# Attention rows scaled by ScalarE out of PSUM and gated by GpSimd, in a hybrid decoder layer

**Trace summary.** One profiled execution on the slowest core, in us unless ns is written; L12 is line 12 of the kernel. 1 busy time (PEld: TensorE's weight loads), 2 busy tenths in 40 slices (PEclk: granted clock), 3 DMA queues, 4 the chain that ended last, 5 costly groups with the idle time before them and its releaser, 6 DMA issues.

```text
span 748.3 us, 13815 instructions; the slowest of 8 cores (738.2 to 748.3 us)
## 1 busy us (share of the span) xinstructions
PE 620.6 (83%) x4109; PEld 308.5 (41%) x4180; DVE 551.6 (74%) x1413; ACT 329.3 (44%) x525; POOL 287.4 (38%) x188
## 2 busy tenths in 40 slices
PE   0155764999799999998999889999999999999963
PEld 0022321444344544454445434444444544444431
DVE  1001353778598898899899648987888998899987
ACT  0040214336444664444447435745644654445431
POOL 4001022244254444444456104444444444455442
PEclk9997877999899999999899979999999999999987
DMA  8999996569473333323535676562262223223231
GB/s 167 188 181 175 190 256 156 130 174 147 84 207 78 87 110 92 79 81 97 201 109 142 195 241 185 131 193 78 69 199 79 78 78 78 79 78 99 79 93 56
DMA packets 67225, 97.67 MB, mean 131 GB/s; under 512 B 43808, under 2 KB 49184, under 8 KB 64576
## 3 DMA queue, kind: packets, MB, share of 16 engines
q1 hardware_dynamic: 60352, 81.58, 39.9%
q0 software_dynamic: 6800, 15.21, 13.1%
HBM read 79.99 MB, written 24.38 MB: 139 GB/s over the span
## 4 chain that ended last, share of the span: by engine, by line
PE 51%; DVE 14%; DMA 10%; another core or an unknown queue 10%; issue 7%; ACT 4%; SPq 2%; DVEq 1%; POOLq 0%; ACTq 0%
PE ps L309 26%; PE ps L345 10%; PE ps L326 6%; DMA xt<-wout 3%; DMA mixT<-mixed 2%; PE ps L333 2%; DMA tabt<-tabs 2%; ACT Eb L692 2%; DVE rA L774 2%; DVE sg L789 2%; PE ps L371 2%; DMA srs<-xT_s 1%; DVE Sst L960 1%; DVE rc L811 1%
## 5 line engine op out<-in xcount | busy, mean ns | idle before, releaser
L345 PE MATMUL ps<-wog,mixT 128*128 128x512 bf16 x525 | 127.2, 397 | 17.3 <-DVE gS L976 10.5
L1048 POOL TENSOR_TENSOR qkr<-rA,rB 128x1024 bf16<-128x1024 f32 x33 | 83.2, 2522 | 109.1 <-DVE rB L782 109.1
L1029 POOL TENSOR_TENSOR ot<-ot,lnb_bc 128x1024 f32<-128x1024 f32 x32 | 75.6, 2363 | 95.7 <-ACT ot L666 54.7
L1035 POOL TENSOR_TENSOR scr<-scr,smalls_s 128x1 f32<-128x1 f32 x33 | 45.6, 1383 | 148.9 <-DVE scr L847 146.8
L345 PEld LDWEIGHTS ps<-wog,mixT 128*128 128x128 bf16 x528 | 53.0, 101 | 84.7 <-issue 27.8
L326 PE MATMUL ps<-hT,wsb_q 128*128 128x512 bf16 x242 | 62.5, 406 | 8.9 <-ACT hT L607 7.0
L309 PE MATMUL ps<-wsb_vr,hT 128*128 128x512 bf16 x261 | 64.2, 389 | 5.5 <-DMA wsb_vr<-w_vr 5.1
L309 PE MATMUL ps<-wsb_gr,hT 128*128 128x512 bf16 x261 | 64.1, 390 | 3.9 <-DMA wsb_gr<-w_gr 3.6
L697 ACT ACTIVATE Eb<-ps 128x1024 bf16<-128x1024 f32 x30 | 30.7, 1024 | 76.9 <-PE ps L371 76.9
L309 PE MATMUL ps<-wsb_kr,hT 128*128 128x512 bf16 x250 | 62.9, 394 | 1.9 <-DMA wsb_kr<-w_kr 1.0
L774 DVE TENSOR_TENSOR rA<-ps,tabt 128x1024 f32<-128x1024 f32 x33 | 39.9, 1209 | 31.9 <-PE ps L309 22.8
(11 more groups left out here) (147 smaller groups left out, 1106.5 us busy)
## 6 DMA issues: line engine op xcount, KB each, us to landing
xT_s<-xT SPq DMA_DIRECT2D x8, 2048.0 KB, 9.4
xt<-xp SPq DMA_DIRECT2D x32, 512.0 KB, 4.3
yp<-ot SPq DMA_DIRECT2D x31, 512.0 KB, 3.1
tabt<-tabs SPq DMA_DIRECT2D x33, 128.0 KB, 3.9
wog<-wada POOLq DMA_DIRECT2D x2, 1024.0 KB, 16.7
sld<-wada POOLq DMA_DIRECT2D x2, 1024.0 KB, 43.5
cch<-wada POOLq DMA_DIRECT2D x2, 1024.0 KB, 50.0
sld<-srT SPq DMA_DIRECT2D x8, 256.0 KB, 4.7
```

The lines of the kernel that those rows point to most:

```text
L345: ins = e.matmul(bank(2 + nh), mixT[:, kc, :], wog[:, kc, nh * 512:(nh + 1) * 512], start=kc == 0, stop=kc == 7)
L1029: e.tensor_tensor(o, o, lnb_bc[:], ALU.add).then_inc(p_yout, 1)
L1035: e.tensor_tensor(rsl, vpl, smalls[:, 16:17], ALU.pow).then_inc(p_rsl, 1)
L1048: e.tensor_tensor(qkr[:].rearrange("p h d -> p (h d)"), rA[:], rB[:], ALU.add).then_inc(p_qk, 1)
```

**Old kernel.**

| what | value |
|---|---|
| time, median of 3 runs | 752.68 us (748.42 to 752.93) |
| profiled execution | 749.86 us, span of its slowest core 748.3 us (cores 738.2 to 748.3 us) |
| mean granted TensorE clock of that core | 0.950 |
| TensorE matmul busy | 620.6 us (83%) |
| VectorE busy | 551.6 us (74%) |
| ScalarE busy | 329.3 us (44%) |
| GpSimd busy | 287.4 us (38%) |
| chain that ended last | TensorE 51%, VectorE 14%, DMA 10%, another core or an unknown queue 10%, issue 7%, ScalarE 4% |

**Reference program.**

```python
h = x * (1.0 + scale[:, None, :]) + shift[:, None, :]      # cond = silu(c) @ w_ada + b_ada
z = h @ w_in            # q_a, k_a, v_a, g_a, q_r, k_r, v_r, g_r
# group A: windowed attention, 8 query heads of 64, 2 key heads, with learned sinks
p = jnp.exp(s - m)
p = p / (p.sum(-1, keepdims=True) + jnp.exp(sink - m))
o_a = jnp.einsum('bnhgqk,bnkhd->bnqhgd', p.astype(v.dtype), v)
# group B: chunkwise retention, 4 heads of 128, then GroupNorm
o_r = ((o_r - mu) * lax.rsqrt(var + GN_EPS)).reshape(B, T, D_RET).astype(x.dtype) * gn_w
mixed = jnp.concatenate([o_a * jax.nn.silu(g_a), o_r * jax.nn.silu(g_r)], axis=-1)
y = mixed @ w_out
r = (DEEPNORM_ALPHA * x + gate[:, None, :] * y).astype(jnp.float32)
return layer_norm(r) * ln_w + ln_b
```

**Modification.** VectorE keeps the sink sum and the reciprocal. The rows of each head are now scaled by ScalarE, eight activations of 128x64 with the reciprocal as scale, out of PSUM into `attn` (float32, the first half of the buffer `rB` that the rotation also uses); GpSimd then multiplies `attn` by the gates in one operation of 128x512 into `mixed`. ScalarE does its part after `scale_groups` and ahead of the tile's modulation, GpSimd ahead of LayerNorm's power. It waits for the rotation's addition of tile u+1, which still reads `rB`. The last tile keeps the eight fused operations on VectorE.

```diff
+    attn = rB[:, 0:512]
+    oview = ps[:, 2048:3072].rearrange("p (k c) -> p k c", k=2)[:, :, 0:260].rearrange("p k (g c) -> p k g c", c=65)
...
         def chunk_in_four(u):
             todo = TSLOT.get(u, [])
             if len(todo) > 1:
-                e.wait_ge(v_mixA, at(u))
+                e.wait_ge(a_att, at(u))
                 project_T(*todo[1], 4)
...
                 if u > 0:
-                    e.wait_ge(v_mixA, u)
+                    e.wait_ge(a_att, u)
                 scores(u, "c", t_Sc)
...
+        def attention_scale(u):
+            e.wait_ge(t_o, at(u))
+            e.wait_ge(v_rden, at(u))
+            e.wait_ge(p_qk, at(u + 1))
+            for hd in range(8):
+                ins = e.activation(out=attn[:, hd * 64:hd * 64 + 64], in_=oview[:, hd // 4, hd % 4, 0:64], func=AF.Copy,
+                                   scale=rden[:, hd:hd + 1])
+            ins.then_inc(a_att, 1)
...
                 scale_groups(u)
+                if nxt:
+                    attention_scale(u)
                 for g, k0, k1 in HSLOT.get(u, []):
                     modulate(g, k0, k1)
...
+                    if it == 14:
+                        attention_scale(u)
...
         def rotate_sin(u):
+            if u > 1:
+                e.wait_ge(p_mixA, u - 1)
...
             if u >= 2:
-                e.wait_ge(v_mixA, u - 1)
+                e.wait_ge(p_mixA, u - 1)
                 e.wait_ge(v_gc, u - 1)
...
             if u > 0:
-                e.wait_ge(v_mixA, u)
-            step(e.tensor_tensor(d3, view[:, :, :, 64], s3, ALU.add))
+                e.wait_ge(a_att, u)
+            step(e.tensor_tensor(d3, oview[:, :, :, 64], s3, ALU.add))
             after_steps()
-            step(e.reciprocal(rden, den))
-            after_steps()
-            if u > 0:
-                e.wait_ge(d_mt, 16 * u)
+            e.reciprocal(rden, den).then_inc(v_rden, 1)
+
+        def attention_apply(u):
+            e.wait_ge(v_rden, at(u))
+            e.wait_ge(d_mt, 16 * u)
             for hd in range(8):
-                ins = e.scalar_tensor_tensor(mixed[:, hd * 64:hd * 64 + 64], view[:, hd // 4, hd % 4, 0:64], rden[:, hd:hd + 1],
+                ins = e.scalar_tensor_tensor(mixed[:, hd * 64:hd * 64 + 64], oview[:, hd // 4, hd % 4, 0:64], rden[:, hd:hd + 1],
                                              sg[:, u % 2, hd * 64:hd * 64 + 64], ALU.mult, ALU.mult)
             ins.then_inc(v_mixA, 1)
...
                 if u == U - 1:
                     attention_finish(u)
+                    attention_apply(u)
                     gate_out(u - 1)
...
+        def attention_gate(u):
+            e.wait_ge(a_att, at(u))
+            e.wait_ge(v_sg, at(u))
+            if u > 0:
+                e.wait_ge(d_mt, 16 * u)
+            e.tensor_tensor(mixed[:, 0:512], attn, sg[:, u % 2, 0:512], ALU.mult).then_inc(p_mixA, 1)
...
                 if nxt:
                     rotate_add(u + 1)
                     decay_keys(u + 1)
+                    attention_gate(u)
                 if u > 0:
                     row_rstd(u - 1)
...
         def turn_mixed(u):
-            e.wait_ge(v_mixA, at(u))
+            e.wait_ge(p_mixA, at(u))
             e.wait_ge(a_mixR, at(u))
```

More of the change, by code:

```diff
@@ L286, in build_program @@
         "t_Sn t_Scc t_oT t_dSs t_us")
-    (a_ct, a_esink, a_hT, a_T, a_kf, a_vf, a_vr, a_va, a_tg, a_Ec, a_Ep, a_Sbf, a_mixR, a_mixT, a_qkrT, a_on,
+    (a_ct, a_esink, a_hT, a_T, a_kf, a_vf, a_vr, a_va, a_tg, a_Ec, a_Ep, a_Sbf, a_att, a_mixR, a_mixT, a_qkrT, a_on,
      a_En, a_Ecc, a_Sbs, a_oT, a_uT) = sems(
-        "a_ct a_esink a_hT a_T a_kf a_vf a_vr a_va a_tg a_Ec a_Ep a_Sbf a_mixR a_mixT a_qkrT a_on "
+        "a_ct a_esink a_hT a_T a_kf a_vf a_vr a_va a_tg a_Ec a_Ep a_Sbf a_att a_mixR a_mixT a_qkrT a_on "
         "a_En a_Ecc a_Sbs a_oT a_uT")
-    (v_scT, v_scG, v_cond, v_g0, v_g1, v_gS, v_gnwf, v_wo, v_hTs, v_P, v_gy0, v_gy, v_lnr, v_Ec, v_Ep, v_S, v_vpe, v_rot, v_gc, v_mixA, v_vpl,
+    (v_scT, v_scG, v_cond, v_g0, v_g1, v_gS, v_gnwf, v_wo, v_hTs, v_P, v_gy0, v_gy, v_lnr, v_Ec, v_Ep, v_S, v_vpe, v_rot, v_gc, v_rden, v_mixA, v_vpl,
      v_sg, v_lnc, v_En, v_Ecc, v_Snw, v_last, v_step) = sems(
-        "v_scT v_scG v_cond v_g0 v_g1 v_gS v_gnwf v_wo v_hTs v_P v_gy0 v_gy v_lnr v_Ec v_Ep v_S v_vpe v_rot v_gc v_mixA v_vpl "
+        "v_scT v_scG v_cond v_g0 v_g1 v_gS v_gnwf v_wo v_hTs v_P v_gy0 v_gy v_lnr v_Ec v_Ep v_S v_vpe v_rot v_gc v_rden v_mixA v_vpl "
         "v_sg v_lnc v_En v_Ecc v_Snw v_last v_step")
-    p_ones, p_qk, p_ks, p_rstd, p_rsl, p_vm4, p_yout = sems("p_ones p_qk p_ks p_rstd p_rsl p_vm4 p_yout")
+    p_ones, p_qk, p_ks, p_rstd, p_rsl, p_vm4, p_mixA, p_yout = sems("p_ones p_qk p_ks p_rstd p_rsl p_vm4 p_mixA p_yout")
     def pe_program(e):
@@ L336, in mixed_transposes @@
         def mixed_transposes(u):
-            e.wait_ge(v_mixA, at(u))
+            e.wait_ge(v_mixA, 1)
             e.wait_ge(a_mixR, at(u))
@@ L855, in attention_finish @@
         def attention_finish(u):
-            view = banks(4).rearrange("p (k c) -> p k c", k=2)[:, :, 0:260].rearrange("p k (g c) -> p k g c", c=65)
             d3 = den.rearrange("p (k g) -> p k g", k=2)
```

**Estimate beforehand.** TensorE's matmul chain was taken to bound tiles with extra TensorE work, VectorE the plain tiles. Losses of +21 us from ScalarE's order less a 10.5 us gain gave about +10 us: 761 us, 749 to 771 us in 8 of 10 cases.

**Outcome.** Slower: a run takes 2.5% more time than it did.

The changed kernel takes 770.4 us (median), the kernel before 751.4 us; the ratio of their runs is 1.0247, with a 95% interval of 1.0207 to 1.0287. One of its four executions took 834.5 us in a slower state that every kernel here falls into at times, and all ratios go by the other executions alone (769.0 us at the median for the changed kernel). The profiled execution took 771.82 us, and the span of its slowest core is 770.3 us (cores 761.5 to 770.3 us), with a mean granted TensorE clock of 0.933 where it was 0.950.

The account below looks back on a forecast made before the run.

Parts of the forecast that it names:

- gain in tiles paced by VectorE: In about seven plain tiles, nearly all of the 1.63 us a tile taken from VectorE comes back: 7 x 1.5 = -10.5 us.
- tiles 3, 7, 20 and 24: Modulation queues behind the attention scaling, so the score matrix starts 1.6 us later in each: 4 x 1.6 = +6 us.
- tiles 4, 8, 21 and 25, each with the tile behind it: Plain tiles with modulation: they lose their gain and about 1.2 us more, +5 us.
- tiles 1, 15 and 18, each with the tile behind it: Delay by the later modulation: tile 15, with 5.74 us of modulation, +4.5, tile 18 +3.5, tile 1 perhaps +2 us.
- The mechanism of the loss: On ScalarE in tile 7: scaling 255.8 to 257.9, modulation to 260.8, copies to 262.4; score matrix +1.6 us from 260.87.
- What was rightly left out: Gated rows reach the transposing DMA some 2 us later; slack of several us before the next output projection, counted as nothing.

**Why the prediction was right, and where its terms were off.**

**The main cause.** The change is slower because it puts ScalarE's scaling, which must wait for TensorE's attention sums and VectorE's reciprocal, ahead of the modulation, which waits for nothing of this tile. ScalarE works in program order, so in eleven of 33 tiles the modulation (four operations in 2.9 us, or eight in 5.7) moves from time in which ScalarE was idle to behind the scaling, and the copy of the transposed queries and keys behind it comes late. TensorE waited 25.9 us for that copy, 1.3 us before the change. With the same work on the same engines and only the modulation put first the kernel took 732.9 us in place of 770.4 and was 2.1% faster than the kernel before (95% interval 1.4 to 2.9%); with the kernel before made to modulate late and nothing else changed the ratio was 1.040. The Trainium skill, "Perfetto Trace Analysis", section on the Tensor Engine's timeline, calls VectorE, ScalarE and GpSimd "strict FIFO"; the traces agree, as ScalarE idled 2.93 us ahead of the scaling in tile 8 while the modulation, which runs in just that time when it stands first, stood behind it.

**How good the forecast was.** The prediction said 761 us, slower by about 10 us, in a range up to 771 us. The kernel took 770.4 us, 19.0 us more than the kernel before: the direction was right, the size was about half, and the range held by 0.6 us. Up to the start of the last tile the terms compare like this, measured by when VectorE starts each tile's retention weights, at the median of the eight cores, less the same in the kernel before:

| term | forecast, us | measured, us |
|---|---|---|
| gain in tiles paced by VectorE | -10.5 | -10.2 |
| tiles 3, 7, 20 and 24 | +6 | +1.8 |
| tiles 4, 8, 21 and 25, each with the tile behind it | +5 | +9.5 |
| tiles 1, 15 and 18, each with the tile behind it | +10 | +18.6 |
| up to the start of tile 1 | none | +2.2 |
| sum | +10.5 | +21.9 |
| of this, TensorE's clock | none | +8.8 |

**The gain in the tiles paced by VectorE was right.** The prediction took 1.5 us in each of seven plain tiles (no extra work for TensorE or ScalarE), 10.5 us in all. Tiles 10 to 14, 17 and 27 to 31 gained 4.7 + 1.2 + 4.3 = 10.2 us, 9.5 of them in the seven tiles that were named. In tiles 14, 17 and 30 it was 1.2 us of the 1.63 freed. The rest went to a neighbour. In the plain tile 13 of the changed kernel (GpSimd and VectorE, timeline):

```profile
372.19 2.56 POOL L1067 TENSOR_TENSOR qkr<-rA,rB 128x1024 bf16<-128x1024 f32 x1 [2.40 <-DVE rB L800]
...
374.19 1.63 DVE L851 SCALAR_TENSOR_TENSOR ot<-xt,ot 128x1024 f32<-128x1024 f32 x1
...
374.95 1.78 POOL L1084 TENSOR_TENSOR ks_b<-qkr,smalls_s 128x512 bf16<-128x512 bf16 x1 [0.20 <-POOL qkr L1067]
```

Before, the fused multiplications stood between the reciprocal and the residual's addition, which began 1.7 us behind the reciprocal, when GpSimd's rotation addition was over, and took 1.22 us in this tile. Now it begins 0.04 us behind the reciprocal, while the rotation addition still runs for 0.56 us, and takes 1.63 us. Where the rotation addition ended within 0.06 us of the reciprocal, as in tile 8, the residual's addition kept its 1.23 us.

**The mechanism of the loss was right.** The prediction said that the modulation would queue behind the scaling and delay the copy and the score matrix: 1.6 us in tile 7. There the gap, TensorE's wait for the copy ahead of the score matrix, is 0.96 us, as the scaling took 1.75 us, not 2.1, and the tile became 0.8 us longer. The modulation started right behind the scaling, as forecast.

**Tiles 3, 7, 20 and 24 were put too high, tiles 4, 8, 21 and 25 too low.** The prediction gave the first four the 1.6 us of tile 7, together 6 us. Over the one tile they stood at 0.0, 0.8, 0.15 and 0.9 us. Tiles 3 and 20 have one and two further chunks of projections between the gates and the score matrix, so TensorE came to the score matrix later than the copy and no gap opened. One tile had been read for four with different work. The other four, tiles without a chunk, were put at 5 us together; with the tile behind each they cost 9.5 us, 2.4 of them by the clock. In the tiles behind them (5, 9, 22 and 26) 0.7 to 0.8 us each stays with the gaps filled, and the cause of that was not sought. That the two groups come out at 11.3 us where 11 had been forecast is luck.

**The tiles with eight modulations were put too low.** The prediction had 4.5, 3.5 and 2 us for tiles 15, 18 and 1, 10 us together. With the tile that follows each they cost 6.9, 5.9 and 5.8 us, 18.6 together. Their gaps were 3.8, 5.45 and 5.0 us. Of the 8.6 us that were missing, 6.4 us are the clock of the next paragraph (2.0 in tile 2, 2.8 in 16, 1.6 in 19). A part of two gaps belongs to neither the order nor the clock: in tiles 15 and 18 the rotation addition, which must leave the shared buffer `rB` before the scaling may write it, ended 0.6 and 0.5 us behind the reciprocal. What a buffer of its own for `attn` would give back was not run.

**A term was missing: TensorE's clock.** Behind the gaps of 3.8 us and more TensorE went on at its lower level (1.2 GHz) for a time on every core, behind the four gaps of 2.2 us in 19 of 32 cases: the granted clock was 0.67 over 3.5 us behind tile 8, a projection that takes 1.9 us took 3.02 us, and 3.46 us behind the 5.45 us gap of tile 18. With the gaps filled by matmuls of no use the clock was 1.00 there and the kernel took 757.3 us, with 8.8 us gained in just the tiles behind the gaps. The Trainium skill, "TensorE: Matmul & The Clock Gate", Part 1, says that the gate follows how busy TensorE has recently been and names 1.2 and 2.4 GHz as its two levels; the trace agrees with both. No term of the prediction held this. Its 8.8 us and the 2.2 us ahead of tile 1 are nearly all of the 11.4 us between the two sums of the table. With the gaps filled the last tile starts 10.6 us later than in the kernel before, the sum that was forecast, though by terms that were off both ways.

**What was rightly left out.** The gated rows reach the transposing DMA 1.5 to 2 us later, and that cost nothing visible: with the modulation first this delay stands, and the tiles paced by TensorE keep their period (18.98 us in tiles 3, 6, 10, 23 and 27 in every kernel of this study, to 0.01 us). Of the time ahead of tile 1 (+2.2 us in the changed kernel, -0.3 to -0.6 in all the others) the cause was not sought; it may be scatter of the first loads.

**What to carry to other kernels.**

When work moves to an idle engine, find the place in that engine's program order, not only the free time: an instruction that waits for a late producer must stand behind all that could run during the wait. The price of a wait put at the wrong place is read from the next instruction that another engine needs (here a copy that starts 4.4 us after the scaling), and it has to be read in each kind of tile. When the wait falls on TensorE, add to the gap what the lower clock costs behind it.

**What the runs showed of the hardware that was not expected.**

- The same gap on TensorE brought the granted clock down on some cores and not on others. In the changed kernel the lower level followed the 2.2 us gap of tile 8 on seven of eight cores (20.1 to 20.5 us for tile 9, where the eighth took 18.8 us), that of tile 4 on four, that of tile 21 on two and that of tile 25 on six. With the modulation put first it followed the gap of 2.0 us in tile 18 on four of eight. After the gap of 0.96 us behind tile 7 the projection took its usual time, 1.67 us for the seven matmuls recorded, and no core fell behind it.
- When VectorE's residual addition, with two inputs in SBUF, overlapped a GpSimd operation that reads SBUF, the one that started second got longer, by the overlap less about 0.15 us. In tile 8 of the changed kernel the residual's addition began 0.2 us ahead of the key decay and kept its 1.23 us, and the decay took 1.90 us, not 1.04. In tile 9 the decay was first and kept its 1.04 us, and the residual's addition took 1.87 us. Before the change the same decay ran beside VectorE operations that read PSUM and took 1.04 us. The Trainium skill, "SBUF — State Buffer", section "Who interferes with whom", says that such a pair contends and that a VectorE instruction with at most one SBUF input does not; the two traces agree.
- Eight scalings of 128x64 out of PSUM took 1.75 us, 0.22 us each in a row, though the profile's mean of one is 330 ns: neighbours overlap, so the sum of means (2.6 us) would have been half again too much.
